# Output projection behind the mixers' first and second weight tile, rows stored and loaded later

## The chip, the cores and the metric

The kernel runs on the eight cores of one Trainium2 chip. Each core does one of eight prompt sequences (2048 tokens) and 16 of 128 sample sequences (8 tokens each, 128 rows in all) with a copy of all weights; the cores don't talk to each other. The metric is the device time of the slowest core in microseconds.

## The reference, cut to what matters

Two layers, each with four token mixers side by side, an output projection, and a feed-forward part:

```
z = x @ w_in                      # 2576 columns, divided among the mixers
A: B * conv3(C * h)               # gated short convolution
B: gated linear attention, 4 heads
C: GLU, depthwise conv31, LayerNorm, swish
D: gMLP over chunks of 128 positions
x = LN(alpha * x + concat(y_a, y_b, y_c, y_d) @ w_out)
x = LN(alpha * x + relu(x @ w_ff1)^2 @ w_ff2)
```

The recurrences run along the tokens, so the blocks of one sequence go through a mixer in order. Outputs are the rows of x and the states of the mixers.

## The kernel before, in words

A core's tokens are cut into four blocks of 512 prompt tokens for each layer, in chunks of 128; the fourth block of a layer (k = 3 and 7) has the 128 sample rows as a fifth chunk. There are eight blocks k in all, 0 to 3 in layer 0 and 4 to 7 in layer 1. For block k there are: the turns (`turn`, line 866: eight transposes of a chunk's rows into `xbM`), the projections of the mixers (`v`, `lr`, `gate`, `g`, `ah`, `q`, `k`, `ac`, `ab` and so on, line 826), the output projection (`op`, one of 8 matmuls for each chunk and half of the columns), the transposes of its norm's rows (`tr`, line 1091), the up products (`up`, line 826, 8 for a quarter of the hidden width) and the down products (`dn`, line 1110).

One list of stages, STAGES, is worked out ahead of time, and every engine walks through it in that order and does its part of each stage. While the feed-forward part of block k runs, `all_stages` weaves the mixers of block k+2 and the output projection of block k+1 between its up and down products; `weave` does so by planned costs (`PE_US`, `room_of`). The output projection is cut in two halves (columns 0 to 511 of all chunks, then 512 to 1023), which are put into the mixers' list at two places i and j. `with_followers` places what follows a product some planned microseconds later: `n0` (a sum of squares on ScalarE), `n2` (VectorE's sums of the second norm and a power on GpSimd, line 1747), `n2b` (VectorE's two passes over the row, lines 1362 and 1365), `st` (SyncE stores the rows, line 1857) and `al` (SyncE loads the residual rows of a later block, line 1765). `n1` and `n1b` are the same for the norm behind the output projection; `ln` reloads a norm's constants (line 1807).

The rows of a chunk lie in one of nine buffers (NACC). `al` of the chunk nine further on waits until the `st` from its buffer has landed. The rows for the turns are loaded once more, in bf16, by `xr` on GpSimd's queue (line 1707) into two row buffers; an `xr` waits until the turn two before it is done on TensorE.

Weights come in tiles of 1 MB from a bf16 image in HBM, by `wl` on SyncE's queue (line 1796; in block 0 some by GpSimd with a cast, line 1696). `with_transfers` places a `wl` when the last use of its slot is planned, or 16 us ahead of its own first use, whichever is later. Feed-forward tiles (("f", k, 2) to ("f", k, 17)) have a ring of three slots, `s_fr`; the mixers' tiles ("m", k, i), in the order 0, 1, 2, 4, 3, and the two tiles of the output projection ("f", k, 0) and ("f", k, 1) share a ring of two slots, `s_mr`, in the order MRING. While blocks 1 to 3 run, GpSimd also casts the weights of layer 1 (`wx`, line 1717) in transfers of 1 MB.

TensorE's results go to PSUM banks in three pools: three banks in turn for the mixers, the output projection and the transposes, one for the attention's output, four for up and down products. A product waits until the bank it takes has been read by ScalarE or VectorE. Each engine works in order, so a wait at its head holds everything behind it; that is true of SyncE's queue too, which is throttled by its waits alone and not by the planned times.

Of the kernel before, what the change touches and what calls it, by code (L numbers as in the profile page):

```python
# [23 lines left out]
NBLK = NSB * DEPTH  # L24
# [18 lines left out]
def nchunks(k):  # L43
    return 5 if has_sample(k) else 4
# [14 lines left out]
def acc_seq(k, c):  # L59
    return 4 * k + sum(1 for q in range(k) if has_sample(q)) + c  # L60
# [14 lines left out]
MRING = [("m", 0, 0), ("m", 0, 1), ("f", 0, 0), ("f", 0, 1)] + [("m", 1, ti) for ti in MORDER]  # L75
for _k in range(2, NBLK + 1):
    _m = [("m", _k, ti) for ti in MORDER] if _k < NBLK else []
    MRING += [("f", _k - 1, 0)] + _m[:1] + [("f", _k - 1, 1)] + _m[1:]


FIRST_CASTS = [0, 1] + ff_tiles(0)
# [141 lines left out]
def op_stages(k):  # L223
    return [("op", k, c, ch) for ch in range(2) for c in range(nchunks(k))]
# [12 lines left out]
def weave(fs, ms):  # L237

    total, mtotal = sum(us_of(x) for x in fs), sum(room_of(x) for x in ms)
    out, done, mdone, prev, j = [], 0.0, 0.0, 0.0, 0  # L240
    for x in fs:
        out.append(x)
        done += us_of(x)
        while j < len(ms):
            room = room_of(ms[j])

            if mdone - (0.0 if room else 0.7 * prev) > mtotal * min(1.0, 1.05 * done / total):
                break
            out.append(ms[j])
            mdone += room  # L250
            prev = room or prev
            j += 1
    return out + ms[j:]
# [11 lines left out]
def spread(xs, ys, lead, step):  # L265

    out, j, at = [], 0, lead
    for i, x in enumerate(xs):
        out.append(x)
        while j < len(ys) and i + 1 >= at:  # L270
            out.append(ys[j])
            j += 1
            at += step
    return out + ys[j:]


def ff_parts(k):


    if has_sample(k):  # L280
        return [x for q in range(3) for x in up_stages(k, q) + dn_stages(k, q)], up_stages(k, 3), dn_stages(k, 3)
    u = [up_stages(k, q)[h:h + 4] for q in range(4) for h in (0, 4)]
    d = [dn_stages(k, q) for q in range(4)]
    return u[0] + u[1] + u[2] + d[0] + u[3] + u[4] + d[1] + u[5] + u[6] + d[2], u[7], d[3]
# [6 lines left out]
def all_stages():  # L291


    fs, ups, dn = ff_parts(0)
    m0, m1 = mixer_stages(0), mixer_stages(1)
    turns = [x for x in m1 if x[0] in ("x0", "turn")]
    i = m0.index(("cconv", 0, 0, 0))
    out = m0[:i] + spread(m0[i:], turns, 1, 0.4) + op_stages(0)
    m1 = [x for x in m1 if x not in turns]
    out += spread(m1[:9], [("tr", 0, c) for c in range(nchunks(0))], 6, 1) + weave(fs[:20], m1[9:])  # L300
    rest = []
    for k in range(NBLK):
        if k:
            fs, ups, dn = ff_parts(k)
        else:
            fs = fs[20:]
        ms = []
        if k + 2 < NBLK:
            ms = mixer_stages(k + 2)
            i, j = ms.index(("turn", k + 2, 2)), ms.index(("ah", k + 2, 0))  # L310
            ops = op_stages(k + 1)
            n = len(ops) // 2
            ms = ms[:i] + ops[:n] + ms[i:j] + ops[n:] + ms[j:]
            if k + 3 == NBLK:
                i = ms.index(SPLIT)
                ms, rest = ms[:i], ms[i:]
        elif k + 1 < NBLK:
            ms = rest + [("pause", k)] + op_stages(k + 1)
        out += weave(fs, ms) + ups
        n = nchunks(k + 1) if k + 1 < NBLK else 0  # L320
        out += spread(dn, [("tr", k + 1, c) for c in range(n)], len(dn) - n - 1, 1)
    return out


def with_followers(stages):

    todo, out, now = [], [], 0.0

    def later(us, *stage):
        todo.append((now + us, len(out) + len(todo), stage))  # L330

    for c in range(4):
        later(0.0, "al", 0, c)
    later(0.0, "mcon", 0)
    later(0.0, "dl", 0)
    for i, t in enumerate([("m", 0, 0), ("m", 0, 1)] + FRING[:3]):
        later(0.0, "ws", 0, t)
        for c in range(4, NACC):
            if i == 2:
                later(0.0, "al", *CHUNKS[c])  # L340
    later(40.0, "ln", 0, 0)
    later(90.0, "ln", 0, 1)
    for j in FIRST_CASTS[2:8]:
        later(19.0, "wy", 0, j)
    for s in stages:
        while todo and min(todo)[0] <= now:
            x = min(todo)
            todo.remove(x)
            out.append(x[2])
        due = []  # L350
        if s[0] == "tr":
            due = [(a, s[1]) + z + (c,) for c in range(s[2] + 2) for a, z in (("n0", (0,)), ("n1", ()), ("n1b", ()), ("nc", ()))]
        elif s[0] in ("x0", "op") and acc_seq(s[1], s[2]) >= NACC:
            k, c = CHUNKS[acc_seq(s[1], s[2]) - NACC]
            due = [("n0", k, 1, c), ("n2", k, c), ("n2b", k, c)]
        for x in sorted(todo):
            if x[2] in due:
                todo.remove(x)
                out.append(x[2])
        out.append(s)  # L360
        now += us_of(s)
        k = s[1]
        if s[0] == "op" and s[3]:
            later(0.9, "n0", k, 0, s[2])
            later(2.0, "n1", k, s[2])
            later(4.5, "n1b", k, s[2])
            if s[2] < 2 and not k:
                later(4.6, "nc", k, s[2])
        elif s[0] == "dn" and s[2] == 3 and s[3]:
            c = s[4]  # L370
            later(0.9, "n0", k, 1, c)
            later(2.0, "n2", k, c)
            later(4.5, "n2b", k, c)
            later(7.0, "st", k, c)
            a = acc_seq(k, c) + NACC
            if a < len(CHUNKS):
                later(11.0, "al", *CHUNKS[a])
            if c == nchunks(k) - 1 and k == NSB - 1:
                later(9.0, "ln", k + 1, 1)
        if s == ("up", k, 3, 7) and k + 1 < NBLK:  # L380
            later(0.0, "nc", k + 1, 0)
            later(0.1, "nc", k + 1, 1)
        if s[0] == "tr" and s[2] + 2 < nchunks(k):
            later(0.0, "nc", k, s[2] + 2)
        if s[0] == "tr" and s[2] >= nchunks(k) - 2 and k + 2 < NBLK:
            later(0.0, "xr", k + 2, s[2] - nchunks(k) + 2)
        if s == ("op", NSB - 1, nchunks(NSB - 1) - 1, 1):
            later(12.0, "ln", NSB, 0)
    while todo:
        x = min(todo)  # L390
        todo.remove(x)
        out.append(x[2])
    return out
# [34 lines left out]
CHUNKS = [(k, c) for k in range(NBLK) for c in range(nchunks(k))]  # L428
# [1560 lines left out]
```

## Time and profile before

| | |
|---|---|
| median of 3 runs | 1755.55 us (1751.37 to 1756.73) |
| the profiled execution, slowest core | 1768.38 us |
| its span, first to last instruction (core 5) | 1766.8 us |
| spans of the eight cores | 1718.0 to 1766.8 us |
| granted TensorE clock, mean of a core | 0.942 (core 5) to 0.971 |
| DMA moved on core 5 | 296.62 MB, mean 168 GB/s |

The profile is one execution of the program; all views are of its slowest core. Busy times are sums over an engine's instructions. In a timeline a row is one instruction or several alike in succession (x8), and the bracket gives the idle time of the engine ahead of it and what ended that time.

### The profile page before, as it was taken

How to read it: one execution, taken by the hardware profiler on the slowest of the kernel's cores; microseconds unless marked ns; L12 is line 12 of the kernel's file. 1: busy time of each engine (PE TensorE's matmuls, PEld its weight loads, DVE VectorE, ACT ScalarE, POOL GpSimd, SP SyncE). 2: the span in 40 equal slices, each digit the busy share in tenths (PEclk: the TensorE clock that was granted, in tenths of full speed). 3: DMA queues.
4: the chain of work that ended last, by engine and by line, in shares of the span. 5: the costliest groups of instructions: out<-in, count | busy, mean ns of one | idle time of the engine just before them, and what ended most of it. 6: DMA issues, size and time to landing. Idle time of an engine off the chain costs nothing.

```text
span 1766.8 us, 29495 instructions; the slowest of 8 cores (1718.0 to 1766.8 us)
## 1 busy us (share of the span) xinstructions
PE 1587.6 (90%) x9938; PEld 807.6 (46%) x9938; DVE 859.4 (49%) x1854; ACT 685.3 (39%) x1264; POOL 164.5 (9%) x184
## 2 busy tenths in 40 slices
PE   5667999998798789999999997999999889999996
PEld 2333444443444444444555553454444444444453
DVE  2643433645257335674546535554535654365325
ACT  3234324424431344533643353433542343336233
POOL 1200110111011001110101101000100100000000
PEclk9787878999998899999999998999999999999998
DMA  9999658868598849999798738432843354424332
GB/s 201 220 144 196 202 111 161 195 110 250 170 174 156 147 111 260 194 218 183 228 210 195 150 143 251 170 128 96 236 177 120 112 204 156 147 96 169 120 119 84
DMA packets 104402, 296.62 MB, mean 168 GB/s; under 512 B 17186, under 2 KB 67874, under 8 KB 80162
## 3 DMA queue, kind: packets, MB, share of 16 engines
q1 hardware_dynamic: 48834, 238.33, 40.6%
q0 software_dynamic: 54720, 56.14, 26.2%
q8 instruction: 84, 1.38, 0.3%
q14 instruction: 60, 0.49, 0.1%
q10 hardware_dynamic: 704, 0.29, 0.1%
HBM read 313.41 MB, written 68.62 MB: 216 GB/s over the span
## 4 chain that ended last, share of the span: by engine, by line
PE 71%; DMA 11%; DVE 8%; issue 6%; ACT 3%; POOL 1%; DVEq 0%; SPq 0%; ACTq 0%; POOLq 0%
PE pst L826 40%; PE pst L1110 24%; DMA s_fr<-w_in 3%; DMA s_mr<-wc 2%; DMA x<-s_acc 2%; DVE s_acc L1362 2%; PE pst L1042 2%; DMA s_fr<-wc 1%; DMA scr<-stc 1%; ACT scr L1274 1%; DMA s_fr<-w_ff 1%; PE pst L1091 1%; DVE s_acc L1365 1%; POOL scr L1737 1%; DVE s_hbuf L1671 0%
## 5 line engine op out<-in xcount | busy, mean ns | idle before, releaser
L1110 PE MATMUL pst<-s_fr,s_hbuf 128*128 128x512 bf16 x2176 | 521.8, 391 | 16.7 <-DMA s_fr<-wc 13.4
L826 PE MATMUL pst<-s_xbF,s_fr 128*128 128x512 bf16 (+1 forms) x2560 | 512.1, 352 | 6.0 <-ACT s_sring L1321 5.1
L826 PEld LDWEIGHTS pst<-s_xbF,s_fr 128*128 128x128 bf16 x2560 | 230.4, 99 | 246.4 <-issue 36.1
L1321 ACT ACTIVATE s_sring<-pst 128x512 f32<-128x512 f32 x320 | 169.3, 532 | 440.1 <-PE pst L826 371.6
L1110 PEld LDWEIGHTS pst<-s_fr,s_hbuf 128*128 128x128 bf16 x2176 | 212.6, 100 | 263.2 <-issue 57.0
L826 PE MATMUL pst<-s_xbM,s_mr 128*128 128x512 bf16 (+1 forms) x1200 | 243.8, 353 | 3.9 <-ACT scr L1178 2.1
L1678 DVE SCALAR_TENSOR_TENSOR s_acc<-s_acc,pst 128x512 f32<-128x512 f32 x204 | 139.3, 687 | 220.8 <-PE pst L1110 220.6
L826 PEld LDWEIGHTS pst<-s_xbM,s_mr 128*128 128x128 bf16 x1200 | 108.7, 99 | 122.0 <-issue 26.4
L1671 DVE TENSOR_TENSOR s_hbuf<-s_sring 128x512 bf16<-128x512 f32 x120 | 73.3, 611 | 168.9 <-ACT s_sring L1321 168.3
L826 PE MATMUL pst<-s_mr,s_ymix 128*128 128x512 bf16 x544 | 132.1, 392 | 3.3 <-ACT s_ymix L1290 3.1
L1324 ACT ACTIVATE s_hbuf<-s_sring 128x512 bf16<-128x512 f32 x200 | 113.5, 567 | 19.2 <-ACT s_sring L1321 1.1
L1747 POOL TENSOR_TENSOR s_fst<-s_fst,s_cNH 128x1 f32<-128x1 f32 x68 | 56.6, 832 | 580.5 <-DVE s_fst L1355 580.5
L1132 ACT ACTIVATE s_junk<-s_acc 128x512 bf16<-128x512 f32 x136 | 85.4, 628 | 60.7 <-DVE s_acc L1656 38.1
L1656 DVE SCALAR_TENSOR_TENSOR s_acc<-s_acc,pst 128x512 f32<-128x512 f32 x68 | 46.7, 687 | 108.2 <-PE pst L826 62.6
L1365 DVE SCALAR_TENSOR_TENSOR s_acc<-s_acc,s_fst,s_lng 128x1024 f32<-128x1024 f32 x68 | 87.3, 1285 | 12.4 <-DVE s_acc L1362 11.9
L1362 DVE SCALAR_TENSOR_TENSOR s_acc<-s_acc,s_fst,s_lng 128x1024 f32<-128x1024 f32 x68 | 87.2, 1282 | 0.7
L1680 DVE SCALAR_TENSOR_TENSOR s_acc<-s_acc,pst 128x512 f32<-128x512 f32 x68 | 46.8, 688 | 81.5 <-PE pst L1110 81.3
L826 PEld LDWEIGHTS pst<-s_mr,s_ymix 128*128 128x128 bf16 x544 | 54.0, 100 | 70.6 <-issue 18.2
L826 PE MATMUL pst<-s_mr,s_xbM 128*128 128x256 bf16 x512 | 67.6, 290 | 11.9 <-DMA s_mr<-wc 9.4
L826 PEld LDWEIGHTS pst<-s_mr,s_xbM 128*128 128x128 bf16 x512 | 52.1, 104 | 30.8 <-issue 20.4
L1728 POOL TENSOR_TENSOR scr<-scr,s_cNH 128x8 f32<-128x8 f32 (+1 forms) x18 | 29.2, 1625 | 298.9 <-DVE scr L1493 298.9
L1274 ACT ACTIVATE scr<-scr 128x256 bf16<-128x256 f32 (+1 forms) x40 | 20.8, 591 | 80.2 <-DVE scr L1649 80.2
(171 smaller groups left out, 1242.4 us busy)
## 6 DMA issues: line engine op xcount, KB each, us to landing
s_fr<-wc SPq DMA_DIRECT2D x118, 1024.0 KB, 6.7
s_mr<-wc SPq DMA_DIRECT2D x42, 1024.0 KB, 9.9
wc<-w_ff POOLq DMA_DIRECT2D x22, 1024.0 KB, 36.1
wc<-s_fr SPq DMA_DIRECT2D x13, 1024.0 KB, 10.6
s_fr<-w_ff POOLq DMA_DIRECT2D x10, 1024.0 KB, 13.3
x<-s_acc SPq DMA_DIRECT2D x17, 512.0 KB, 7.0
s_acc<-x SPq DMA_DIRECT2D x17, 512.0 KB, 8.0
s_acc<-xp SPq DMA_DIRECT2D x16, 512.0 KB, 10.8
```

The source lines that it names most:

```text
L826: ins = pe.e.matmul(out, lhsT, rhs, start=start and i == 0, stop=stop and i == len(pieces) - 1, **kw)
L1110: ins = pe.e.matmul(b.c(0, 512), hidden(k, q, hc, c * 128, 128), w.c(hc * 512, 512), start=hc == 0, stop=hc == 7)
L1132: act.e.activation(junk.c(0, 512), a.c(0, 512), AF.Square, accum_out=stat(k, w, c).c(2 + ch, 1)).then_inc(*up("sq", k, w, c, ch))
L1321: act.e.activation(r.c(0, tn), bank("up", k, q, hc, t).c(0, tn), AF.Relu).then_inc(*free("up", k, q, hc, t))
L1324: act.e.activation(hidden(k, q, hc, t0, tn), r.c(0, tn), AF.Square).then_inc(*up("hid_a", k, q, hc, t))
L1362: dve.e.scalar_tensor_tensor(x.c(0, 1024), x.c(0, 1024), f.c(12, 1), g.c(0, 1024), ALU.subtract, ALU.mult).then_inc(*up("nb", k, w, c))
L1365: dve.e.scalar_tensor_tensor(x.c(0, 1024), x.c(0, 1024), f.c(14, 1), g.c(1024, 1024), ALU.mult, ALU.add).then_inc(*up("nx", k, w, c))
L1656: dve.e.scalar_tensor_tensor(x.c(0, 512), x.c(0, 512), ALPHA, bank("op", k, c, ch).c(0, 512), ALU.mult, ALU.add, accum_out=stat(k, 0, c).c ...
L1671: dve.e.tensor_tensor(hidden(k, q, hc, t0, tn), x, x, ALU.mult).then_inc(*up("hid_v", k, q, hc, t))
L1678: ins = dve.e.scalar_tensor_tensor(x.c(0, 512), x.c(0, 512), 1.0 if q else ALPHA, bank("dn", k, q, ch, c).c(0, 512), ALU.mult, ALU.add)
L1680: ins = dve.e.scalar_tensor_tensor(x.c(0, 512), x.c(0, 512), 1.0, bank("dn", k, q, ch, c).c(0, 512), ALU.mult, ALU.add, accum_out=stat(k, ...
L1747: pool.e.tensor_tensor(f.c(14, 1), f.c(13, 1), cNH.c(0, 1), ALU.pow).then_inc(*up("nr", k, w, c))
```

## The change

The two halves of the output projection of block k+1 move back in the list: the first from ahead of `turn 2` of the mixers of block k+2 to ahead of `ah 0`, where the second was; the second from there to ahead of `ac 0`. The ring of two slots gets the order of the new uses: the mixers' first tile, then the first output tile, the second mixer tile, the second output tile, and the rest. The stores `st` are placed 16 planned us behind the product and no longer 7 (but for the last block), the loads `al` 22 and no longer 11.

```diff
@@ -75,7 +75,7 @@
 for _k in range(2, NBLK + 1):
     _m = [("m", _k, ti) for ti in MORDER] if _k < NBLK else []
-    MRING += [("f", _k - 1, 0)] + _m[:1] + [("f", _k - 1, 1)] + _m[1:]
+    MRING += _m[:1] + [("f", _k - 1, 0)] + _m[1:2] + [("f", _k - 1, 1)] + _m[2:]
@@ -307,7 +307,7 @@
             ms = mixer_stages(k + 2)
-            i, j = ms.index(("turn", k + 2, 2)), ms.index(("ah", k + 2, 0))
+            i, j = ms.index(("ah", k + 2, 0)), ms.index(("ac", k + 2, 0))
             ops = op_stages(k + 1)
             n = len(ops) // 2
             ms = ms[:i] + ops[:n] + ms[i:j] + ops[n:] + ms[j:]
@@ -371,10 +371,10 @@
             later(4.5, "n2b", k, c)
-            later(7.0, "st", k, c)
+            later(7.0 if k + 1 == NBLK else 16.0, "st", k, c)
             a = acc_seq(k, c) + NACC
             if a < len(CHUNKS):
-                later(11.0, "al", *CHUNKS[a])
+                later(22.0, "al", *CHUNKS[a])
```

## Rows read from the trace of the kernel before

**Rows 1.** The page's first part: busy time, share of the span, instructions.
```profile
PE 1587.6 (90%) x9938; PEld 807.6 (46%) x9938; DVE 859.4 (49%) x1854; ACT 685.3 (39%) x1264; POOL 164.5 (9%) x184
```
**Rows 2.** SyncE's own waits: total us, times, longest.
```profile
SPq L464 <- DVE s_acc L1365: 169.9, 35, 20.4
```
**Rows 3.** Timeline of SyncE's queue, 400 to 470 us: start, us.
```profile
429.75 12.76 SPq L1765 DMA_DIRECT2D s_acc<-xp  x3
...
443.07 1.35 SPq L1796 DMA_DIRECT2D s_mr<-wc  x2
```
**Rows 4.** Timeline of TensorE at three seams: instructions that waited.
```profile
420.26 0.61 PE L866 MATMUL pst<-s_cmask,s_row 128*128 128x128 bf16 x8 [2.74 <-DMA s_row<-xp]
...
424.85 0.61 PE L866 MATMUL pst<-s_cmask,s_row 128*128 128x128 bf16 x8 [2.25 <-DMA s_row<-xp]
...
456.48 3.41 PE L826 MATMUL pst<-s_mr,s_xbM 128*128 128x256 bf16 x16 [9.08 <-DMA s_mr<-wc]
...
702.50 3.28 PE L1110 MATMUL pst<-s_fr,s_hbuf 128*128 128x512 bf16 x8 [3.91 <-DMA s_fr<-wc]
...
1093.44 0.61 PE L866 MATMUL pst<-s_cmask,s_row 128*128 128x128 bf16 x8 [1.45 <-DVE s_acc L1656]
1102.60 6.33 PE L1110 MATMUL pst<-s_fr,s_hbuf 128*128 128x512 bf16 x16 [8.55 <-DMA s_fr<-wc]
```
**Rows 5.** The same timeline: first ups and turns at the seams.
```profile
413.90 3.62 PE L826 MATMUL pst<-s_xbF,s_fr 128*128 128x512 bf16 x16
...
667.74 5.34 PE L826 MATMUL pst<-s_xbF,s_fr 128*128 128x512 bf16 x24
672.92 0.61 PE L866 MATMUL pst<-s_cmask,s_row 128*128 128x128 bf16 x8
673.36 1.89 PE L826 MATMUL pst<-s_xbF,s_fr 128*128 128x512 bf16 x8
...
696.25 0.61 PE L866 MATMUL pst<-s_cmask,s_row 128*128 128x128 bf16 x8
...
1062.74 5.34 PE L826 MATMUL pst<-s_xbF,s_fr 128*128 128x512 bf16 x24
...
1252.53 5.34 PE L826 MATMUL pst<-s_xbF,s_fr 128*128 128x512 bf16 x24
```
**Rows 6.** The page's DMA issues: count, KB each, median us to landing.
```profile
s_mr<-wc SPq DMA_DIRECT2D x42, 1024.0 KB, 9.9
```
**Rows 7.** Timeline of GpSimd: powers (L1747) and row loads (L1707) at the seams.
```profile
423.97 0.57 POOL L1707 DMA_DIRECT2D s_row<-xp  x1
...
676.36 1.49 POOL L1747 TENSOR_TENSOR s_fst<-s_fst,s_cNH 128x1 f32<-128x1 f32 x1 [2.58 <-DVE s_fst L1355]
677.81 1.11 POOL L1707 DMA_DIRECT2D s_row<-x  x2
...
1075.82 1.10 POOL L1707 DMA_DIRECT2D s_row<-x  x2
...
1262.60 1.10 POOL L1707 DMA_DIRECT2D s_row<-x  x2
```
**Rows 8.** Landings of row loads issued at 424.0, 677.8, 1059.7, 1075.8, 1262.6.
```profile
DMA to landing us min/median/max: 8.5/8.5/8.5
...
DMA to landing us min/median/max: 9.7/10.8/11.9
...
DMA to landing us min/median/max: 4.2/4.2/4.2
...
DMA to landing us min/median/max: 10.0/11.0/12.0
...
DMA to landing us min/median/max: 7.2/8.4/9.6
```
**Rows 9.** Timeline of VectorE behind the seam of 668 us.
```profile
740.89 0.69 DVE L1656 SCALAR_TENSOR_TENSOR s_acc<-s_acc,pst 128x512 f32<-128x512 f32 x1
...
750.25 1.28 DVE L1365 SCALAR_TENSOR_TENSOR s_acc<-s_acc,s_fst,s_lng 128x1024 f32<-128x1024 f32 x1 [0.17 <-DVE s_acc L1362]
```

## The prediction

> **What bounds the kernel now.** I read the busy table first: TensorE is busy 90% of the span [rows 1], so the time is TensorE's own work plus the other 179 us of the span. What the change can move is in six places that look alike. I call them the seams: the point where block k's last down products end, the first up products of block k+1 start, and the mixers of block k+3 begin with their transposes ("turns"). Five of them lie at 414, 668, 856, 1063 and 1253 us (mixers 3 to 7); the sixth, without a norm beside it, is at 255 us (mixers 2).
>
> Next I read SyncE's waits. It issues every weight load from the image, every store of finished rows and every load of residual rows, in one order, and a wait in it holds all that stands behind. It stood 170 us in 35 waits for the second pass of a layer norm [rows 2]: the stores are written 7 us of planned TensorE time behind their product, and the norm needs longer. SyncE's timeline at the first seam shows what it does [rows 3]: residual loads that take from 429.75 until 442.5 to go out, because each waits for the landing of the store that frees its slot, and only then the weight tile of the next mixers, at 443.07. TensorE wanted that tile at 447.4 and got it at 456.5 [rows 4]. So the time is lost to the order of SyncE's queue, with the landing on top.
>
> **What comes back.** The stores go to 16 us and the residual loads to 22 us of planned time. Written out, SyncE's list at a seam then has the next up tile, the mixers' first tile and the first down tile ahead of all or nearly all stores. In front of each store the norm is done, or nearly. The waits that this removes are, on the profiled core [rows 4]: 9.08 us at 456, 3.91 at 702, 8.55 at 1103, and 1.45 at 1093 (there a transpose waits for a bank held by a DVE operation that itself waits for a late residual); about 1.3 at 1283 to 1289 by the same view. The two turns at 420 and 425 wait 2.74 and 2.25 us for rows that share the DMA engines with a weight tile and stores. Sum 29.3 us. Behind the long waits the granted clock is at the lower of its two levels for a moment: 16 products of 512 columns took 6.33 us at 1103 against 3.62 [rows 5], 2.7 us more; 8 took 3.28 at 702 against 1.89, 1.4 more; I take 1.4 for the one at 456 too. Together 5.5 us. **Back: 34.8 us.**
>
> The ring of mixer tiles keeps its depth of two. New order: first mixer tile, first output tile, second mixer tile, second output tile, third. I checked each tile's cover between the last use of its slot and its own first use, in planned time: 12.1 us or more everywhere. The thinnest are the third mixer tiles at the seams of 255 and 414 us (15.6 at the latter before). Such loads land in 9.9 us in the median [rows 6]; I book nothing, and 0 to 4 us for the range.
>
> **What the change adds: the third turn.** The step that moves is eight or ten output products of 8 matmuls each, first half from between the second and third turn to behind the g projections, second half from there (ahead of the stages ah) to between the stages k and ac. TensorE's total is unchanged; the same up and down products stand between. But the rows for the turns come through two row buffers: the load for turn 2 can go only when turn 0 is done, on GpSimd's queue, behind the four or five small powers of the finished block's norms (one instruction a chunk), which wait for VectorE's sums. At 668 the last power runs at 676.36 and both row loads go at once, at 677.81 [rows 7]. Today four or five output products and as many ups stand behind turn 1 and hide this: turn 2 comes at 696.25 [rows 5]. With the change only two ups stand there.
>
> So, for each seam: TensorE's arrival at turn 2, against issue plus landing of its row. An up product takes 5.18/3 = 1.73 us (667.74 to 672.92, three products) and a turn 0.44 (672.92 to 673.36) [rows 5].
> - 414: five ups and two turns from 413.90, 423.4. Issue 423.97 [rows 7] plus 8.5 [rows 8] is 432.5. Wait 9.1, in which the two early turns' waits are contained.
> - 668: six ups and two turns, 679.0. Issue 677.81 plus 9.7, the first of the pair, is 687.5. Wait 8.5.
> - 1063: six ups and two turns from 1062.74, 1074.0. Issue 1075.82, because there are five chunks' powers. The pair landed in 10.0 and 12.0 amid stores; the rows issued at 1059.7 in 4.2. After the change SyncE stands at the reload of the norm's constants, which waits for the fifth chunk's norm, so that the stretch is quiet: I take 5.4, a little above the 4.2. Wait 7.2.
> - 1253: seven ups and two turns from 1252.53, 1265.5. Issue 1262.60 plus 7.2 is 1269.8. Wait 4.3.
> - 856 and 255 by the same two views: 1.1 (ups there are 2.17 us with the sample tokens) and 2.9.
> Sum 33.1 us. Everything on TensorE's queue is behind this wait: the next two ups, turn 3 and the V projection, then ScalarE's relu, which waits for the ups. Turn 3's row comes 0.6 us behind turn 2's and two ups cover it. Four of these waits are over 4 us and should be followed by a restart at the lower clock: 4 times 1.4 us, 5.6.
>
> Bounds: with 4.2 us of landing at all six, the nearest quiet row, the waits are 15.7 us; with 12.0, the slowest of the pairs, 61.6. I take each seam's own row because what is in flight beside it hardly changes: at 668 a weight tile and a store go 2.5 us ahead of the row loads before and after. Restarts: 0 to 4 times 2.7.
>
> The Trainium skill, page "DMA: Bandwidth & Descriptors", section "Queues, rings and completion order", says that each DMA engine takes turns between its queues packet by packet, so that a row load from GpSimd's queue would take at most about twice its lone time beside a busy SyncE queue. By it the landing is 8.4 us at the most, the waits about 40 us at the most and not 61.6; the trace's pairs at 9.7 to 12.0 us are two loads at a time, so this neither confirms nor refutes it.
>
> **The second half of the output products.** Their evictions and norms move beside the gated convolution's multiplications (stages ac) on VectorE. At the seam of 668 the eviction of the last one is at 740.89 and the last norm pass starts at 750.25, with VectorE full between [rows 9]. The last pass ends 11 us behind the product; with 3 us of the stages ac and kmask in between, the second ac eviction would end some 15 us behind it, and the projection ab 1 that needs its bank is 12.4 us of TensorE time behind it. Wait 3 us there (five chunks, and the weights of the long convolution are built beside it), nothing at four chunks. Bounds 0 and 3 at each of the six seams, 18.
>
> **Sum.** Back 34.8; added 33.1 + 5.6 + 3 = 41.7. Net 7 us slower: the profiled execution took 1768.4 us (span 1766.8 and 1.6 around it) and would take 1775.4. It stands 12.8 us above the median of the three runs, 1755.55, so I carry the difference over: 1762.5 us, 0.4% slower. This measurement can tell some 0.3%, 5.3 us, from no change.
>
> **Rivals.**
> 1. *The rows land in a quiet stretch (faster).* Stores and residual loads leave the stretch, and if that brings the landing to 5.0 us everywhere, the waits are 1.4, 5.6, 3.8, 0, 6.8 and 2.1, 19.7 us, with two restarts, 2.8, and no VectorE wait: 12 us faster, 1743 us. For it: the landings of 4.2 [rows 8]. Against: SyncE isn't held by planned time, only by its waits, so stores still go as soon as their norm is done. It turns on the landing: below 6.5 us on average the sign is this one.
> 2. *Turn 2 is not late at all.* If the powers on GpSimd came before turn 1, the whole 34.8 us would come back: 1721 us. Against: no time lies between power and issue in [rows 7], and nothing of VectorE's work ahead of the last power moves.
> 3. *VectorE and DMA engines become the bound (clearly slower).* Landings of 10 us at all seams but the first give 46 us, restarts of 2.7 give 11, VectorE 9: 31 us slower, 1787 us. For it: VectorE is busy for most of the 20 us behind a seam, and the casts of the second layer's weights share the DMA engines behind the seams of 414, 668 and 856.
> 4. *The change doesn't do what it says:* SyncE isn't late by its order but by bandwidth, and the waits at 456, 702 and 1103 stay. That is 22 us on top of the forecast, part of case 3. Against: the tile at 443.07 was issued only 4 us ahead of its use while its slot had been free for long.
>
> **Chances.** Forecast (within some 10 us of 1762.5) 0.45, of which 0.20 is within 0.3% of before; case 1, 0.28, of which 0.05 within 0.3%; case 2, 0.07; cases 3 and 4, 0.20. Faster 0.30, same 0.25, slower 0.45. The range for 8 in 10: 1738 leaves out case 2 and the tail of case 1, 1786 half of case 3. The likeliest case alone: 1752 to 1773.
>
> **What would show it.** Right: turns of the third row with idle time put down to the row's DMA at five or six seams, 4 to 9 us each; none or nearly none left for the mixers' first tile and the first down tile; SyncE's waits for the norm's last pass far below 170 us. Wrong: third turns without a wait (case 2), or a row landing at 5 us (case 1), or waits on weight tiles still there (case 4); idle time ahead of the projections ab put down to VectorE beyond the one place (case 3).

## The result, and the profile after

The changed kernel takes 1778.09 us, the median of four runs (1776.51 to 1779.31), against 1753.46 us before, also of four: 24.6 us more, a ratio of 1.014 with an interval of 1.0116 to 1.0164. On another chip the ratio was 1.0153 (1.0124 to 1.0183). The prediction had 7 us more, so the direction is right and the size is not. Its profiled execution took 1777.63 us. Times, ratios and means over several executions leave out those in which the cores of one die had a lower granted clock and took clearly longer.

The page of the changed kernel, first part and three of the costliest groups:

```profile
span 1775.1 us, 29474 instructions; the slowest of 8 cores (1755.1 to 1775.1 us)
PE 1570.1 (88%) x9938; PEld 802.9 (45%) x9938; DVE 858.4 (48%) x1854; ACT 685.2 (39%) x1264; POOL 161.8 (9%) x184
L1110 PE MATMUL pst<-s_fr,s_hbuf 128*128 128x512 bf16 x2176 | 510.8, 384 | 1.6 <-ACT s_hbuf L1324 1.3
L826 PE MATMUL pst<-s_xbM,s_mr 128*128 128x512 bf16 (+1 forms) x1200 | 242.6, 352 | 9.7 <-DVE scr L1457 5.4
L866 PE MATMUL pst<-s_cmask,s_row 128*128 128x128 bf16 x272 | 25.3, 251 | 62.9 <-DVE s_row L1375 19.8
```

The same two groups of the kernel before, of its slowest core:

```profile
L826 PE MATMUL pst<-s_xbM,s_mr 128*128 128x512 bf16 (+1 forms) x1200 | 243.8, 353 | 3.9 <-ACT scr L1178 2.1
L866 PE MATMUL pst<-s_cmask,s_row 128*128 128x128 bf16 x272 | 23.0, 237 | 30.9 <-DVE s_row L1375 17.6 <-ACT s_row L1142 6.6 <-DMA s_row<-xp 5.0
```

Read against [rows 1], TensorE is busy 88% and no longer 90% of the span. The down products (line 1110) wait 1.6 us in all, so the wait of 8.55 us at the first down tile [rows 4] is gone. The turns (line 866) wait 62.9 us, where they waited 30.9; the waits behind lines 1375 and 1142 belong to the start of the program in both, and what rises is the wait for rows, from 5.0 to 36.5 us. And the gated convolution's evictions on VectorE (line 1457; an eviction is the reading of a PSUM bank, which frees it) are a releaser of TensorE, which they were not before.

SyncE did what the change wants. Its waits, the three largest, and its timeline at the seam of 414 us:

```profile
SPq L464 <- PE pst L826: 753.1, 72, 31.7
SPq L464 <- PE pst L1110: 350.5, 40, 15.4
SPq L464 <- DVE s_acc L1365: 95.2, 27, 20.4
```

```profile
413.88 1.86 SPq L1796 DMA_DIRECT2D s_mr<-wc  x1
415.83 3.08 SPq L1857 DMA_DIRECT2D x<-s_acc  x3
428.31 0.33 SPq L1765 DMA_DIRECT2D s_acc<-xp  x1
```

The wait for the norm's last pass has fallen from 169.9 us [rows 2] to 95.2, and the mixers' first tile goes out at 413.88, ahead of the stores and residual loads; before, it went at 443.07 [rows 3].

The six seams, from TensorE's timeline (a turn and the up products behind it):

```profile
257.49 1.01 PE L866 MATMUL pst<-s_cmask,s_row 128*128 128x128 bf16 x8 [7.12 <-DMA s_row<-xp]
258.30 3.62 PE L826 MATMUL pst<-s_xbF,s_fr 128*128 128x512 bf16 x8
...
413.74 0.61 PE L866 MATMUL pst<-s_cmask,s_row 128*128 128x128 bf16 x8 [2.77 <-DMA s_row<-xp]
...
427.01 1.01 PE L866 MATMUL pst<-s_cmask,s_row 128*128 128x128 bf16 x8 [7.03 <-DMA s_row<-xp]
427.81 3.62 PE L826 MATMUL pst<-s_xbF,s_fr 128*128 128x512 bf16 x8
...
680.06 1.01 PE L866 MATMUL pst<-s_cmask,s_row 128*128 128x128 bf16 x8 [7.46 <-DMA s_row<-x]
680.87 5.83 PE L826 MATMUL pst<-s_xbF,s_fr 128*128 128x512 bf16 x16
...
877.65 0.61 PE L866 MATMUL pst<-s_cmask,s_row 128*128 128x128 bf16 x8
...
1081.83 1.01 PE L866 MATMUL pst<-s_cmask,s_row 128*128 128x128 bf16 x8 [6.63 <-DMA s_row<-x]
1082.64 4.64 PE L826 MATMUL pst<-s_xbF,s_fr 128*128 128x512 bf16 x16
...
1267.34 1.01 PE L866 MATMUL pst<-s_cmask,s_row 128*128 128x128 bf16 x8 [5.48 <-DMA s_row<-x]
1268.14 5.74 PE L826 MATMUL pst<-s_xbF,s_fr 128*128 128x512 bf16 x16
```

The third turn waits for its row at five of the six seams, 5.48 to 7.46 us. With the 2.77 of the early turn at 414 that is 36.5 us on this core, where 33.1 were booked. Behind each of the five the granted clock is at the lower of its two levels for a while (0.50 of full speed from 427.0 to 432.5 us); behind the 2.77 it is not (1.00 from 413.7 to 420.0). A turn takes 1.01 us instead of 0.61, 16 products 5.83, 4.64 or 5.74 instead of 3.62, and 8 products 3.62 instead of 1.89. With the second turn at 431.23, which took 1.06, that is 2.1, 2.9, 2.6, 1.4 and 2.5 us, in all 11.6 (2.9 at 414 counts the 0.3 of the eight products behind that turn too).

GpSimd's timeline at the seam of 668, and the landing of the first of its two row loads:

```profile
669.80 1.49 POOL L1747 TENSOR_TENSOR s_fst<-s_fst,s_cNH 128x1 f32<-128x1 f32 x1 [2.58 <-DVE s_fst L1355]
671.25 1.11 POOL L1707 DMA_DIRECT2D s_row<-x  x2
```

```profile
DMA to landing us min/median/max: 8.7/8.7/8.7
```

671.25 plus 8.7 is 679.95, and the turn starts at 680.06. Issue behind the last power, then the landing: the step is as the prediction had it. So is the quiet stretch at 1063, where SyncE stands at the reload of the norm's constants and the row lands in 4.8 us:

```profile
1080.74 0.33 SPq L1807 DMA_DIRECT2D s_lng<-lnv  x1
```

What it had priced at one seam alone is on VectorE. TensorE's timeline at the short transposes `ktr` (of the attention's keys, line 915), which share the mixers' three banks with the gated convolution, and VectorE's in the same stretch:

```profile
493.67 2.33 PE L826 MATMUL pst<-s_xbM,s_mr 128*128 128x512 bf16 x16
...
501.87 0.39 PE L915 MATMUL pst<-s_cmask,scr 128*128 128x128 bf16 x4
505.18 0.27 PE L915 MATMUL pst<-s_cmask,scr 128*128 128x128 bf16 x1 [2.93 <-DVE scr L1457]
505.48 4.43 PE L826 MATMUL pst<-s_xbM,s_mr 128*128 128x512 bf16 x16
```

```profile
499.62 1.28 DVE L1362 SCALAR_TENSOR_TENSOR s_acc<-s_acc,s_fst,s_lng 128x1024 f32<-128x1024 f32 x1
501.07 1.28 DVE L1365 SCALAR_TENSOR_TENSOR s_acc<-s_acc,s_fst,s_lng 128x1024 f32<-128x1024 f32 x1 [0.17 <-DVE s_acc L1362]
...
503.69 0.61 DVE L1431 TENSOR_SCALAR scr<-scr,s_hm 128x512 bf16<-128x512 bf16 x2
...
504.36 0.68 DVE L1457 TENSOR_TENSOR scr<-pst,scr 128x512 bf16<-128x512 f32 x1
504.95 0.18 DVE L1455 TENSOR_TENSOR scr<-pst,scr 128x32 f32<-128x32 f32 x1
```

The last of the transposes (`ktr`) needs the bank that the second of the `ac` evictions, at 504.36, frees; in front of it VectorE does two passes of the projection's own norm. There are five such waits on this core (2.55, 2.93, 1.59, 1.26 and 3.03 us), 11.4 us together where 3 were booked. They have two kinds of consumer. In blocks with sample rows a stage takes two of the three banks, one for the prompt and one for the sample tokens, so the bank is wanted soon: by `ktr` at 505 and 1361, and by the sample part of the second `ac` at 1355. In the other blocks it is `ab` 1, as predicted, at 322 and 765; which stage a row is, I take from the order of the list and of the banks:

```profile
322.25 2.36 PE L826 MATMUL pst<-s_xbM,s_mr 128*128 128x512 bf16 x8 [2.55 <-DVE scr L1457]
```

Behind the three above 2 us the clock falls too: the 16 products above took 4.43 us and those at 493.67, of the same two forms, 2.33. By such rows the three cost 6.3 us more.

### The profile page after: what moved, and what is told of

It is laid out like the page before. It is cut to its first block, busy times and chain, and to the rows that moved or that the text cites. A ratio compares the mean times of both kernels' runs of the same rounds, so it can differ in the third digit from the quotient of the medians.

```text
span 1775.1 us, 29474 instructions; the slowest of 8 cores (1755.1 to 1775.1 us)
## 1 busy us (share of the span) xinstructions
PE 1570.1 (88%) x9938; PEld 802.9 (45%) x9938; DVE 858.4 (48%) x1854; ACT 685.2 (39%) x1264; POOL 161.8 (9%) x184
## 3 DMA queue, kind: packets, MB, share of 16 engines
q0 software_dynamic: 54720, 56.14, 25.5%
## 4 chain that ended last, share of the span: by engine, by line
PE 70%; DVE 10%; DMA 8%; issue 7%; ACT 3%; POOL 1%; DVEq 0%; ACTq 0%; POOLq 0%; SPq 0%
PE pst L826 41%; PE pst L1110 23%; DVE s_acc L1362 3%; DMA s_fr<-w_in 3%; PE pst L1042 2%; DMA s_mr<-wc 2%; DMA s_row<-x 1%; DMA scr<-stc 1%; DMA s_row<-xp 1%; ACT scr L1274 1%; PE pst L1091 1%; PE pst L866 1%; ACT s_sring L1321 1%; POOL scr L1737 1%; DVE s_hbuf L1671 0%
## 5 line engine op out<-in xcount | busy, mean ns | idle before, releaser
L1110 PE MATMUL pst<-s_fr,s_hbuf 128*128 128x512 bf16 x2176 | 510.8, 384 | 1.6 <-ACT s_hbuf L1324 1.3
L826 PE MATMUL pst<-s_mr,s_ymix 128*128 128x512 bf16 x544 | 128.2, 383 | 3.3 <-ACT s_ymix L1290 3.1
L1747 POOL TENSOR_TENSOR s_fst<-s_fst,s_cNH 128x1 f32<-128x1 f32 x68 | 53.6, 788 | 665.2 <-DVE s_fst L1355 665.2
L1365 DVE SCALAR_TENSOR_TENSOR s_acc<-s_acc,s_fst,s_lng 128x1024 f32<-128x1024 f32 x68 | 87.3, 1285 | 12.4 <-DVE s_acc L1362 11.9
L866 PE MATMUL pst<-s_cmask,s_row 128*128 128x128 bf16 x272 | 25.3, 251 | 62.9 <-DVE s_row L1375 19.8
L1187 ACT ACTIVATE scr<-pst 128x512 f32<-128x512 f32 (+1 forms) x40 | 20.5, 532 | 96.7 <-PE pst L826 96.7
## 6 DMA issues: line engine op xcount, KB each, us to landing
wc<-s_fr SPq DMA_DIRECT2D x13, 1024.0 KB, 11.2
x<-s_acc SPq DMA_DIRECT2D x17, 512.0 KB, 10.6
```

The source lines that it names most:

```text
L826: ins = pe.e.matmul(out, lhsT, rhs, start=start and i == 0, stop=stop and i == len(pieces) - 1, **kw)
L1110: ins = pe.e.matmul(b.c(0, 512), hidden(k, q, hc, c * 128, 128), w.c(hc * 512, 512), start=hc == 0, stop=hc == 7)
L1365: dve.e.scalar_tensor_tensor(x.c(0, 1024), x.c(0, 1024), f.c(14, 1), g.c(1024, 1024), ALU.mult, ALU.add).then_inc(*up("nx", k, w, c))
L1747: pool.e.tensor_tensor(f.c(14, 1), f.c(13, 1), cNH.c(0, 1), ALU.pow).then_inc(*up("nr", k, w, c))
```

## The experiments

Idle times below are TensorE's idle time behind 240 us, summed from its timeline by what ended it, as the mean of the eight cores of the profiled execution. "Weights" are waits for tiles of `s_mr` and `s_fr`, "rows" waits for the turns' rows, "residuals" waits behind line 1656 (the eviction that adds a residual), "ac" waits behind line 1457. "Span" is the mean of the eight spans of that one execution; the same kernel's executions differ by several us in it (before, on four chips: 1730 to 1748), so differences of a few us in it mean little. The ratio is to the kernel before, on the same chip, with its 95% interval. Only e1 to e4, e5 to e8, e9 to e11, and e12 with e13 share a chip.

| kernel | ratio | span | idle | weights | rows | residuals | ac |
|---|---|---|---|---|---|---|---|
| before | 1 | 1742.1 | 95.3 | 21.8 | 4.7 | 0.5 | 0 |
| after | 1.0140 (1.0116 to 1.0164) | 1766.5 | 113.8 | 1.5 | 34.3 | 0.2 | 10.2 |
| e9, the change again | 1.0153 (1.0124 to 1.0183) | 1765.6 | 115.4 | 1.8 | 34.8 | 0.2 | 10.3 |
| e1, both halves early | 1.0104 (1.0012 to 1.0195) | 1745.5 | 100.6 | 0.1 | 33.2 | 0 | 0 |
| e8, second half alone | 1.0102 (1.0066 to 1.0138) | 1754.4 | 107.7 | 21.8 | 4.8 | 0.4 | 10.0 |
| e3, projection alone | 1.0319 (1.0203 to 1.0435) | 1779.2 | 126.6 | 9.4 | 37.0 | 0.1 | 10.6 |
| e2, stores later alone | 1.0026 (0.9982 to 1.0071) | 1736.6 | 93.8 | 1.1 | 4.6 | 21.1 | 0 |
| e6, stores a little later | 1.0048 (1.0032 to 1.0064) | 1746.8 | 102.0 | 25.5 | 6.1 | 1.3 | 0 |
| e5, weight tiles earlier | 1.0014 (0.9993 to 1.0034) | 1745.3 | 100.2 | 10.3 | 2.7 | 16.7 | 0 |
| e4, row loads first | 1.0132 (0.9990 to 1.0274) | 1754.4 | 105.4 | 4.5 | 22.4 | 0.2 | 10.6 |
| e7 = e1 and e4 | 1.0004 (0.9991 to 1.0017) | 1744.6 | 100.2 | 5.4 | 24.1 | 0 | 0 |
| e10, norm passes later | 1.0243 (1.0213 to 1.0272) | 1780.0 | 124.9 | 4.8 | 34.8 | 0 | 2.7 |
| e11, turns earlier | 1.0059 (1.0037 to 1.0081) | 1748.0 | 100.7 | 9.6 | 17.0 | 0 | 0 |
| e12, first half split | 0.9991 (0.9969 to 1.0013) | 1735.3 | 95.0 | 7.7 | 8.6 | 12.9 | 0 |
| e13, split, row loads first | 1.0000 (0.9974 to 1.0025) | 1734.8 | 93.5 | 6.0 | 7.7 | 13.7 | 0 |

For e2, e5, e12 and e13 the residuals hold the waits for a turn's eviction (line 1395) as well, for a reason shown at e5. Lines of kernel.py stand one further down in e12, 16 further in e4, e7 and e11, and 17 in e13.

**e9, the change again.**

> The changed kernel as it is, run beside before on this chip, so that the steps of the other runs can be measured from it. Theory A (its loss is its own and not the chip's): 1.2 to 1.6% above before, mean span of the cores 23 to 27 us above that of before. Theory B (a good part of the 24.6 us is the difference of one chip or of one core): under 1%.

Theory A: the loss is the kernel's, not the chip's.

**e1, both halves early.** The second half of the projection goes from ahead of `ac` to ahead of `ah`, behind the first.

```diff
-            i, j = ms.index(("ah", k + 2, 0)), ms.index(("ac", k + 2, 0))
+            i, j = ms.index(("ah", k + 2, 0)), ms.index(("ah", k + 2, 0))
-    MRING += _m[:1] + [("f", _k - 1, 0)] + _m[1:2] + [("f", _k - 1, 1)] + _m[2:]
+    MRING += _m[:1] + [("f", _k - 1, 0)] + [("f", _k - 1, 1)] + _m[1:]
```

> Both halves of the output projection stand together behind the first mixer tile's last stage but ahead of the stages ah; all else is as after the change. Theory A (the projection's second half puts its evictions and norm passes among the gated convolution's multiplications on VectorE, and TensorE then waits for those, 8.6 to 11.4 us a core behind L1457): these waits go to under 2 us, the waits of the third turns for their rows stay at about 34 us, and the time is 1766 to 1770 us, some 10 below the changed kernel. Theory B (VectorE's order is not the cause, the gated convolution is simply late): the waits behind L1457 stay near 10 us and the time stays at 1778 within 4.

Theory A. The waits behind line 1457 are gone and the row waits stay at 33.2. The mean span is 21 us below the changed kernel's: 13.2 of idle time, and 7.8 of TensorE's own time, which is near the 6.3 us of clock priced above and was not traced further. One execution of each is a narrow base. Over all executions the mean span stands 11.9 us above before's on its chip in e1 (3 against 7 executions) and 26.3 in e9 (4 against 7), so 14 us apart; by the ratios, e1's with a wide interval, it is 0.4 to 0.5%. The second half at its new place costs some 14 us by this, and not 3.

**e8, second half alone**, on the kernel before: `j` at `("ac", k + 2, 0)`, the ring with `_m[:2]` ahead of the second output tile.

> The kernel before with only the second half of the output projection moved to ahead of the stages ac; first half, stores and residual loads stay. Theory A (the waits for the gated convolution's evictions come from this half alone, and the row waits from the first half alone): 8 to 11 us a core behind the evictions of the gated convolution, row waits under 6 us, and a time of 5 to 15 us above before, 1757 to 1768 us. Theory B (the gated convolution's waits need the third turn's delay ahead of them, since VectorE and ScalarE are then late together): under 3 us of them and the time of before within 5 us.

Theory A. The groups of the mixers' products and of the transposes `ktr` in e8:

```profile
L826 PE MATMUL pst<-s_xbM,s_mr 128*128 128x512 bf16 (+1 forms) x1200 | 241.2, 349 | 12.7 <-DVE scr L1457 5.4 <-ACT scr L1178 3.8 <-issue 1.2
L915 PE MATMUL pst<-s_cmask,scr 128*128 128x128 bf16 x34 | 3.6, 220 | 6.0 <-DVE scr L1457 6.0
```

5.4 and 6.0 us behind line 1457 on this core; no row wait is needed for them. The time is 1.0% above before, 18 us, a little more than the 5 to 15 us expected, and the mean span over all executions 17.4 us (5 against 16). This and e1 tell the two halves apart: first half, rows; second half, VectorE, at 14 to 17 us.

**e10, norm passes later**: the same waits attacked from VectorE's side.

```diff
-            later(4.5, "n1b", k, s[2])
+            later(16.0 if k > 1 else 4.5, "n1b", k, s[2])
```

> The changed kernel with the last norm pass of the output projection written 16 us of planned time behind its product instead of 4.5 (mixers 2 and later), so that on VectorE it stands behind the gated convolution's evictions; no product is moved. Theory A (TensorE's waits of 8.4 to 11.4 us a core behind L1457 are VectorE doing these passes of 1.28 us each first): the waits fall under 4 us, row waits stay at 34, the time is 6 to 10 us below the changed kernel. Theory B (the evictions are late for another reason, as the products themselves stand too near together): waits of 8 us or more stay and the time is that of the changed kernel within 4 us.

The waits behind line 1457 fell to 2.7 us, as theory A has it, and the kernel became slower, which neither theory has. TensorE's and VectorE's timelines at 762 us on one core:

```profile
762.29 1.44 PE L826 MATMUL pst<-scr,s_diagA 128*128 128x512 bf16 x3 [4.91 <-DVE scr L1475]
```

```profile
758.21 1.28 DVE L1362 SCALAR_TENSOR_TENSOR s_acc<-s_acc,s_fst,s_lng 128x1024 f32<-128x1024 f32 x1
759.66 1.28 DVE L1365 SCALAR_TENSOR_TENSOR s_acc<-s_acc,s_fst,s_lng 128x1024 f32<-128x1024 f32 x1 [0.17 <-DVE s_acc L1362]
760.86 0.68 DVE L1678 SCALAR_TENSOR_TENSOR s_acc<-s_acc,pst 128x512 f32<-128x512 f32 x1
761.46 0.68 DVE L1475 TENSOR_TENSOR scr<-pst,s_cmask 128x512 bf16<-128x512 f32 x1
```

The passes now stand ahead of the next eviction, that of the projections `ab` (line 1475), and TensorE waits 4.91 us there. Over the eight cores the waits behind lines 1475 and 1480 are 11.2 us in the mean. At this one later place the passes find no gap; other places were not tried.

**e3, projection alone**: the changed kernel with `st` at 7 and `al` at 11 us again.

> The changed kernel with stores and residual loads back at 7 and 11 us of planned time, so that only the output projection is moved. Theory A (the projection's place makes the row waits, the stores' place takes away the weight waits): row waits stay at 30 to 38 us a core, and waits for weight tiles stand beside them at 8 us or more, as the mixers' first tile is now wanted some 14 us later than before and is only partly late; 1780 to 1800 us. Theory B (the later stores and not the projection are what costs): at 1755 to 1765 us, row waits under 15 us.

Theory A. The V projection's group (line 878) has the weight waits:

```profile
L878 PE MATMUL pst<-s_xbM,s_mr 128*32 128x512 bf16 (+1 forms) x80 | 6.0, 398 | 10.5 <-DMA s_mr<-wc 9.4 <-DVE s_xbM L1395 1.1
```

Weights 9.4, rows 37.0, ac 10.6. The moved projection takes 12 of the 22 us of weight waits away by itself, and brings both new waits. That it does so because the mixers' first tile is wanted later is argued and not shown. The later stores give the rest: 12.8 us of idle time between e3 and the changed kernel.

**e2, stores later alone**: the kernel before with `st` at 16 and `al` at 22 us.

> The kernel before, with the stores at 16 us and the residual loads at 22 us of planned time and the output projection left where it was. Theory A (the waits for weight tiles come from SyncE's order, and the row waits from the moved projection alone): waits for weight tiles fall from some 22 us a core to 10 or less, no third turn waits (rows under 6 us), the projection's own residual may come late by up to 5 us; time 1738 to 1750 us, 5 to 15 below before. Theory B (the later stores themselves delay the row loads): row waits of 15 us or more and a time above 1755.

Neither theory: the weight waits go and no row wait comes, but 21.1 us of waits for residuals do, where up to 5 were expected. On one core, TensorE, VectorE and SyncE at 1063 us:

```profile
1063.63 3.57 PE L826 MATMUL pst<-s_mr,s_ymix 128*128 128x512 bf16 x8 [10.76 <-DVE s_acc L1656]
```

```profile
1062.79 0.69 DVE L1656 SCALAR_TENSOR_TENSOR s_acc<-s_acc,pst 128x512 f32<-128x512 f32 x1 [12.85 <-DMA s_acc<-x]
```

```profile
1057.22 11.28 SPq L1765 DMA_DIRECT2D s_acc<-x  x3
```

The residual's buffer is free only when the finished rows in it are stored, and they are stored only when their norm is done. With the projection at its old place this chain ends too late, and it holds all of VectorE for 12.85 us. This is what the projection's move is good for: in the changed kernel the residual waits are 0.2 us. The time is that of before within the interval, where 5 to 15 us less were expected.

**e6, stores a little later** (`st` at 12, `al` at 14).

> The kernel before with the stores at 12 us and the residual loads at 14 us of planned time (16 and 22 in the run of the later stores, whose residuals came 18 to 23 us late for the projection). Theory A (the residual waits there came from the loads' later place, so that a middle place has less of both): waits for residuals under 8 us, waits for weight tiles 5 to 15 us, time 1740 to 1750 us. Theory B (the two kinds of waits only trade against each other): their sum stays at 19 to 25 us and the time is that of before within 5 us.

Theory B in the sum, and above it: weights 25.5 and residuals 1.3, and the time is 0.5% above before. With 2 us between them a load stands in SyncE's queue until the store ahead of it has landed: on the slowest core SyncE waits 84.6 us in 17 times for stores, against 40.9 in 9 before.

**e5, weight tiles earlier**: on the kernel before; only the part of the line that changes is shown.

```diff
-max(now, use[tile_after(t)] - 16.0)
+max(now, use[tile_after(t)] - 24.0)
```

> The kernel before, with SyncE's weight loads placed up to 24 us of planned time ahead of their use instead of 16; stores, residual loads and the projection stay. Theory A (the waits for weight tiles come only from where the loads stand in SyncE's queue): waits for weight tiles fall from some 22 us a core to under 8, nothing takes their place, and the time is 15 to 25 us below before, 1728 to 1740 us. Theory B (the earlier tiles share the DMA engines with the turns' rows, or residual loads come late instead, as with the later stores): other waits rise by 10 us or more and the time is within 8 us of before.

Theory B. Weight waits fall to 10.3 us, and 4.4 us for residuals and 12.3 behind line 1395 take their place. That line is only where the wait shows; on one core, VectorE ahead of it:

```profile
1080.00 0.69 DVE L1656 SCALAR_TENSOR_TENSOR s_acc<-s_acc,pst 128x512 f32<-128x512 f32 x1 [8.82 <-DMA s_acc<-x]
...
1082.76 0.68 DVE L1395 COPY s_xbM<-pst 128x1024 bf16<-128x1024 bf16 x1
```

VectorE waited 8.82 us for a residual and then did the turn's copy, for which TensorE waited.

**e4, row loads first**, on the changed kernel: on GpSimd's queue the row loads of the third and fourth turn go ahead of the last chunk's power (of the last two, with five chunks).

```diff
+        for c, x in [(n - 1, ("xr", k, 3))] + ([(n - 2, ("xr", k, 2))] if n == 5 else []):
+            p = ("n2", k - 3, c)
+            if out.index(p) < out.index(x):
+                out.remove(p)
+                out.insert(out.index(x) + 1, p)
```

> The changed kernel with GpSimd's order changed at each seam: the row loads for the third and fourth turns go ahead of the last chunk's small power (of the last two where the block has five chunks). Theory A (the third turn waits because its row load is issued behind the powers, which wait for VectorE's sums): each row wait falls by the time between the turn that frees the buffer and the power, some 3 to 4 us at 414, 668 and 1253 us and some 7 at 1063 us, in all from about 34 to 14 to 20 us; 1757 to 1764 us. Theory B (the landing sets the wait, not the issue): the loads go out earlier but land at the same time, the waits fall by under 6 us and the time is 1772 or above.

Between the two: row waits 22.4 us (14 to 20 expected). At the seam of 668, core 2, the load goes 1.2 us behind the first turn in e4 (656.74, 657.93) and 4.9 behind in the changed kernel (652.51, 657.41), but the landings are:

```profile
L1723 POOL DMA_DIRECT2D s_row<-x x1: 572/572/572, 657.9 to 657.9; - x1
...
  PE pst L882: 5.6, 1
...
DMA to landing us min/median/max: 10.5/10.5/10.5
```

against 8.0 us in the changed kernel. Of 3.7 us of earlier issue 1.2 are left at the turn, which waits 5.6 instead of 6.8. At the seam of 1063 the wait falls from 5.51 to 1.66. The issue behind the powers is so worth 12 of the 34 us of row waits. Whether the kernel is faster by it isn't shown: the interval reaches from 0.999 to 1.027.

**e7, e1 and e4 together.**

> The two edits that each helped the changed kernel together: both halves of the output projection ahead of the stages ah, and GpSimd's row loads ahead of the last powers. Theory A (the two waits are separate): mean span of the cores about 1733 us (1766 after the change, less 21 for the first, less 12 for the second), row waits 24 us, no waits behind L1457 as it was; time 1745 to 1753 us. Theory B (a shorter row wait only moves TensorE ahead into VectorE's or SyncE's work): the mean span stays above 1742 us.

In the two profiled executions the second gain did not add (1744.6 against 1745.5), since 9 us of shorter row waits came back as 5.3 of weight waits and 3.5 elsewhere; that is Theory B. Over all executions the mean span is 2.1 us above before's (7 against 16) where e1's is 11.9 above its own, so up to 10 us of gain remain possible. By the ratio the kernel is level with before.

**e11, turns earlier**, on e7: the norm's transposes two products earlier, the pause ahead of the first turn moved ahead of the third.

> The run with both halves of the projection and GpSimd's row loads early (24 us of row waits), with the transposes of the finished block's norm two products earlier in the down products, the first two turns one to two up products earlier, and the third turn's planned place kept, so that the first turn frees the row buffer some 9 to 12 us ahead of the third turn, where it was 6. Theory A (the third turn's wait is the time from the first turn to the landing, which fixes when the row can come): row waits fall from 24 to 8 us or less, restarts with them, and the time is 15 to 22 us below that run, 1735 us or lower. Theory B (the earlier transposes and turns wait themselves, for the norm, for the bank or for their own rows): waits move there, and the time is within 6 us of that run.

Theory B: rows 17.0, part of them now at the first turn (7.26 us at 253 and 4.63 at 404 on one core), weights 9.6, and 3.5 us in which the earlier transposes of the norm wait for ScalarE's rows.

**e12 and e13, first half split**, on e2: two products ahead of the third turn, the others ahead of the V projection; e13 has e4's row loads too.

```diff
-            ms = ms[:i] + ops[:n] + ms[i:j] + ops[n:] + ms[j:]
+            v = ms.index(("v", k + 2, 0))
+            ms = ms[:i] + ops[:2] + ms[i:v] + ops[2:n] + ms[v:j] + ops[n:] + ms[j:]
```

> The run with the later stores alone, with the first half of the projection split: its first two products stay ahead of the third turn, the other two or three go behind the turns, ahead of the V projection; the second half stays. Theory A (the two costs, residuals late for the projection and rows late for the third turn, can be had small together, as two products cover the row and the others give the residuals some 7 us more): residual waits 5 to 10 us a core (17 to 23 in that run), row waits under 12, waits for weight tiles under 5; 3 to 12 us below before. Theory B (each product moved past the third turn gives back as row wait what it saves as residual wait, or the mixers' tiles are late again behind it): the sum of the three kinds stays at 24 us or more and the time is that of before within 5 us.

> The run before with GpSimd's row loads ahead of the last chunk's power as well. Theory A (the row waits left there are still issue time behind the powers): 2 to 5 us less than without, row waits under 6 us. Theory B (what is left is landing, or the later powers delay the norms, so the stores and the residuals): the same time within 3 us, or slower.

Theory B in both. The three kinds are 29 us in e12 (7.7, 8.6, 12.9) and 27 in e13. In e12 one core waits 13.58 us at a turn at 1074 us behind line 1656 alone:

```profile
1074.04 1.01 PE L867 MATMUL pst<-s_cmask,s_row 128*128 128x128 bf16 x8 [13.58 <-DVE s_acc L1657]
```

No version here beats the kernel before beyond its interval in the time of the slowest core. In the mean of the eight cores e13 is 4.3 us lower (10 against 17 executions) and e12 2.5 (11 against 17), which the slowest core does not show.

## Why the prediction was right in direction and wrong in size

Of the reasons, the row waits, the return of the weight waits, and the issue behind the powers were as predicted. The step that failed is "Wait 3 us there (five chunks, ...), nothing at four chunks", the term for VectorE: 11.4 us were measured, 1.6 of them at the seam where 3 were booked and 9.8 where nothing was, and 6.3 us of restarts behind them. The restarts, "4 times 1.4 us", come second, with 11.6 us for 5.6.

| step of the prediction | booked | measured |
|---|---|---|
| waits of the third turns, early turns of 414 in them | 33.1 | 36.5 |
| restarts at the lower clock behind them | 5.6 | 11.6 |
| VectorE behind the second half | 3 | 11.4 |
| restarts behind those waits | none | 6.3 |
| added, sum | 41.7 | 65.8 |
| back (core 5 before, idle time and restarts) | 34.8 | about 37 |

The measured column is of core 7; "back" is 25.1 us of weight waits (25.3 on core 5 before, 0.2 on core 7 after), 1.5 at residuals, 5.0 of early turns and the 5.5 of restarts, which was taken from [rows 4] and [rows 5] and not measured again. The difference of the two sums, 28.7 us, is for two different cores and not to be matched with the 24.6 to the last us.

- *Third turns.* 7.12, 9.80, 7.46, 0, 6.63 and 5.48 us against 2.9, 9.1, 8.5, 1.1, 7.2 and 4.3. The one large miss is at 255, where the row landed in 10.0 us (6.5 before); the others partly cancel, so that the sum is nearer than its terms. The choice to take each seam's own landing [rows 8] held: 9.4, 8.7, 4.8 and 8.4 us at 414, 668, 1063 and 1253, against 8.5, 9.7, 5.4 and 7.2. Rival 1, rows landing in a quiet stretch, is true of one seam of six.
- *Restarts.* 1.4 us was the smaller of the two values in [rows 5]; four of the five were 2.1 to 2.9. The 2.7 of the same rows, kept as a bound, would have been the better choice.
- *VectorE.* The stretch read in [rows 9] was that of 741 to 750 us alone, and the consumer was taken to be `ab` 1, 12 us on. There the mechanism held: 1.59 us at 765, where the projection has five chunks. But `ab` 1 waited at 322 too, with four chunks in the projection; and in the mixers of blocks 3 and 7, whose own sample rows take a second bank in each stage, `ktr` and the second `ac` want the banks 7.2 us in all earlier than they are free (505, 1355 and 1361). e8 shows the price: the second half alone takes 1.0%, 18 us, with 12.4 us more idle time in its profiled execution.
- *The base.* The forecast subtracted 12.8 us, by which the profiled execution before stood above the median. That core's mean clock was 0.942, where six of the eight had 0.958 to 0.971: its time outside idle was 1663.8 us against 1631 to 1649 on those six, and nothing of it was the change's to keep. The 1775.4 us forecast for a profiled execution is near the 1777.63 measured only because this excess stands in for most of the 17.6 us that the forecast of the change lacks; that is luck.
- *Over all cores* the idle time rises by 18.5 us: rows 29.6 and ac 10.2 up, weights 20.3 and residuals 0.3 down, 0.7 down elsewhere. The other 5.9 of the 24.4 us of mean span are TensorE's own time. Booked were 6.8 us of idle time and 0.1 of restarts. Of the 11.7 us missing in idle time, 7.2 are VectorE's and 3.7 are weight and residual waits that did not come back: 24.3 were booked, from the slowest core, where the mean core had 22.3 and got back 20.6. The 5.9 us hold the two cores of before with the lower clock; against its other six TensorE's own time rises by some 11 us, near the 12.4 of restarts that the rows price (11.6 and 6.3, less 5.5).
- *Rival 4*, weight tiles still late, is out (1.5 us). *Rival 3*, at 1787 us, ends 9 above the measured time. Its restarts of 2.7 and 9 us for VectorE are nearer to what was found than the forecast's; its landings of 10 us were met at one seam.
- *The bound of 8.4 us on a landing.* The Trainium skill, page "DMA: Bandwidth & Descriptors", section "Queues, rings and completion order", states that each DMA engine takes turns between its queues packet by packet; that a row then takes at most about twice its lone time was the prediction's own estimate from it. The fastest landing in the changed trace is 3.7 us (issued at 1060.5 on core 7), and rows that decided a wait took up to 11.1, three times as long. So the bound did not hold here, and the 8.5 us of the single row at 424 [rows 8] was already above it. Whether the engines take turns so, and what else stood in the way of these rows, was not separated.

What stays open is why so many orders end at nearly the same place. Weights, rows, residuals and ac together are 27.0 us before, 26.6 to 29.7 in e2, e5, e7, e11, e12 and e13, and 32.9 in e6. That the chain from norm to store to residual load and the landings under load set this sum is argued from the rows of e2, e4 and e5, not shown.

## What to carry to other kernels

Moving a block of products moves three things: its weight tile, the cover it gave to whatever it stood behind, and the follow-up work of other engines; price each by the nearest consumer of the same bank, at every place where it stands and not at one. Ask of every edit that brings a transfer forward in a queue what is issued later instead: in e2 and e5 the earlier weight tiles became later residuals, and in e7 part of the shorter row waits came back as late tiles. Book a wait of several microseconds on TensorE with its restart, at the larger of the values seen, and correct a profiled execution to the median only after looking at where its core lost the difference.

## What the runs showed of the hardware that was not expected

On core 7 of the changed kernel each of the five row waits of 5.5 to 7.5 us was followed by products at half speed, for 1.4 to 2.9 us of extra time. Three waits behind line 1457, of 2.55 to 3.03 us, cost 1.7 to 2.9, but the row wait of 2.77 us at 414 cost nothing, and neither did two of 1.26 and 1.59: at this length the wait alone does not tell. A row load that was issued 3.7 us earlier in relation to the work around it landed only 1.2 us earlier, in 10.5 us instead of 8.0.
